# Gate logits of the recurrent mixer: a block of their own, or 16 more columns of the small key and value projection

## The chip, the cores and the metric

The kernel is written in Bass, with explicit semaphores, and runs on one core of a Trainium2 chip. The metric is the device time of one execution in microseconds (us). Engines are named as in the profile: PE is TensorE (matmuls and transposes), ACT is ScalarE, DVE is VectorE, POOL is GpSimd, SP issues most DMA transfers. Every engine works through its instructions in the order written; they wait for each other by semaphores.

## What is computed

Two model blocks follow each other on x of 512 tokens by 1024. The change lies in the second, a stack of two hybrid layers. Cut to what matters:

```python
def hybrid_layer(x, layer_idx, norm1_g, w_in, a_conv_w, a_gate_bias, ...):
    h = rms_norm(x, norm1_g)
    proj = jnp.einsum('bsd,de->bse', h, w_in)
    (aq, ak, av, ao, ag, bq, bk, bv, cq, ck, cv, dq, dk, dv, gl) = jnp.split(proj, points, axis=-1)
    y_a = mlstm_branch(aq, ak, av, ao, ag, a_conv_w, a_gate_bias, a_norm_g)
    y_b = gqa_branch(bq, bk, bv, b_qnorm_g, b_knorm_g)
...
def mlstm_branch(q, k, v, o, gates, conv_w, gate_bias, norm_g):
    qk = jax.nn.silu(centred_dwconv(jnp.concatenate([q, k], axis=-1), conv_w))
    q, k = jnp.split(qk, 2, axis=-1)
...
    g = (gates.astype(F32) + gate_bias.astype(F32)).reshape(bsz, s, 4, A_HEADS).transpose(2, 0, 3, 1)
    i_fwd, f_fwd, i_bwd, f_bwd = g[0], g[1], g[2], g[3]
    h_fwd = mlstm_scan(qh, kh, vh, i_fwd, jax.nn.log_sigmoid(f_fwd))
```

`ag` are the 16 gate logits per token (4 kinds by 4 heads), `aq` and `ak` the queries and keys of the first mixer (512 columns each), `bq` (512) the queries and `bk` and `bv` (128 each) the keys and values of the second.

## The kernel before

The big projections are a list of blocks (`ORDER2` names those of a layer): AQ, AG, BQ, BKV, AK, AV and so on. A block reads 1024 inputs in units of two chunks of 128, so AQ, BQ, BKV, AK and AV have four units each. AG, with `gates=True`, is one unit of eight chunks. Products are made exact enough by splitting weights and activations into a high and a low fp32r part, three matmuls for each product (`hH`, `hL`; `wH`, `wL`). The weights of a unit pass through:

- SP: `weight(u)` loads it to `wraw`, one of three slots, when DVE has finished the unit three before (`w_lo`).
- ACT: `split(u)` copies it to `wH` (line 1038) when PE has finished unit u - 2, since there are two slots.
- DVE: `split(u)` subtracts, which gives `wL` (line 1574), when ACT has finished, and releases PE by `w_lo`.
- PE: `group(b, i, t)` does unit i of block b for output bank t, 6 matmuls, and counts `groups`.

On ACT and DVE `dense(l, name, evac, between)` first splits the unit that follows the one PE starts, then calls `between(i)`, which holds other work of this stage, and after the block's last unit evacuates its banks. A "tok" block puts tokens on partitions, one bank per 128 tokens, banks 0 to 3; a "feat" block puts its columns there. Banks 0 to 3 serve all blocks in turn: the first matmul of a bank waits for `free[t]`, the evacuation of the block before. AG alone writes bank 5 (`GATE_BANK`): its 16 weight columns are laid out in a zeroed slot of 128 so that the four kinds of logits come out at partitions 0, 32, 64 and 96, as rows over the 512 tokens.

Other work of this stage, by its names: `conv(c)`, three DVE operations for the convolution of one head (lines 2262, 2263, 2265), `conv_tanh` on ACT (1380), `conv_silu(c)` on DVE (2272); `ag_evac`, the logits with their bias (2218 to 2223) and then exp and log on ACT (1385, 1386, each with a load of its function table); `gate_rows(0)` to `gate_rows(5)` on DVE, with four scans over the rows (2236, 2242); squares of BQ's rows on ACT (1406) and their sums on DVE (2319, 1724); eight small transposes of the finished rows on PE (951) and their copies (2335); and `rotate(t)`, the rotary embedding on DVE (2282 to 2293).

Of the kernel before, what the change touches and what calls it, by code (L numbers as in the profile page):

```python
# [26 lines left out]
P = 128  # L27
# [3 lines left out]
KD = D // P  # L31
# [38 lines left out]
class Block:  # L70


    def __init__(self, name, weight, row0, kchunks, col0, cols, orient, src="h", gates=False, order=None, by_tile=False, bank0=0):
# [7 lines left out]
        self.by_tile = by_tile  # L81

# [24 lines left out]
def block2_dense(l):  # L107
# [3 lines left out]
    out["AG"] = Block("AG", w, 0, KD, COL2["AG"], 16, "feat", gates=True)  # L111
    out["BKV"] = Block("BKV", w, 0, KD, COL2["BKV"], 256, "tok")
# [27 lines left out]
ORDER2 = (["AQ", "AG", "BQ", "BKV", "AK", "AV", "G00", "G01", "CQ", "AO", "CK",  # L140
# [159 lines left out]
def build(nc, a, out):  # L300
# [8 lines left out]
    with ctx:  # L309
# [74 lines left out]
        def view(t, off, shape):  # L384
# [24 lines left out]
        kraw = view(gflat, 2048, (NT, P))  # L409

# [43 lines left out]
            sq_ready ms_ready sd_ready conv_done conv_tanh merged_ready merged_hi merged_lo qk_ready row_abs row_log rows_ready rowt_done rowt_read mcol_ready  # L454
# [11 lines left out]
        def wsrc(b, k0, kn):  # L466
            name, _, l = b.weight.partition(":")
            w = a[name]
            w = w[int(l) if l else 0]
            return w[b.row0 + k0 * P:b.row0 + (k0 + kn) * P, b.col0:b.col0 + b.cols].rearrange(  # L470
                "(k p) n -> p k n", p=P)

        def raw_view(u):
            b, k0, kn, _ = units[u]
            return wraw[:, u % RAW_SLOTS, 0:kn * b.cols].rearrange("p (k n) -> p k n", k=kn)

# [5 lines left out]
        def gate_parts(u):  # L482

            b = units[u][0]
            if b.cols == 8:
                return [(0, 8, 0)]
            return [(0, 4, 0), (64, 4, 4), (32, 4, 8), (96, 4, 12)]
# [30 lines left out]
        def _(sp):  # L518
# [89 lines left out]
        def _(pe):  # L608
# [328 lines left out]
            for l in range(DEPTH):  # L937
# [6 lines left out]
                dense(L, "AG")  # L944
                dense(L, "BQ")
                dense(L, "BKV")

                pe.wait_ge(S["rows_ready"], l + 1)
                for t in range(NT):
                    for w, row in enumerate((row_w, row_m)):  # L950
                        mm = pe.transpose(bank[TP][:, (2 * t + w) * GATE_ROWS:(2 * t + w + 1) * GATE_ROWS],
                                          row[:, t * P:(t + 1) * P], ident[0:GATE_ROWS, 0:GATE_ROWS])
                mm.then_inc(S["rowt_done"], 1)
                dense(L, "AK")
# [58 lines left out]
        def _(act):  # L1013
# [8 lines left out]
            def split(u):  # L1022
# [4 lines left out]
                act.wait_ge(landed[u % RAW_SLOTS], 16 * (u // RAW_SLOTS + 1))  # L1027
# [331 lines left out]
            for l in range(DEPTH):  # L1359
# [15 lines left out]
                dense(L, "AG")  # L1375
# [5 lines left out]

                def rows_and_conv(i):
                    if i == 0:
                        act.wait_ge(S["row_abs"], n("row_abs"))
                        step(A(row_m, row_w, ACT.Exp, scale=-1.0))
                        A(row_m, row_m, ACT.Ln, bias=1.0).then_inc(S["row_log"], 1)
                    if i < 3:
                        conv_tanh(i)
                dense(L, "BQ", copy_to(lambda t: qraw[:, t, :]), between=rows_and_conv)

                def bkv_evac(b, t):
                    A(kraw[:, t, :], bank[t][:, 0:P], ACT.Copy)
                    A(v2b[:, t, :], bank[t][:, P:2 * P], ACT.Copy).then_inc(free[t], 1)
                def q_squares(i):

                    if i == 0:
                        conv_tanh(3)
                    if i == 1:
                        act.wait_ge(S["qk_ready"], 9 * l + 5)
                    if i in (1, 3):  # L1400
                        for t in (i - 1, i):
# [5 lines left out]
                dense(L, "BKV", bkv_evac, between=q_squares)  # L1407
                n("sq_taken", 2)

                def squares(i):  # L1410

                    if i == 0:
                        act.wait_ge(free[NT - 1], by_name[(L, "BKV")].nth[NT - 1] + 1)
# [132 lines left out]
        def _(dve):  # L1546
# [647 lines left out]
            for l in range(DEPTH):  # L2194
# [21 lines left out]
                def ag_evac(b, t):  # L2216

                    V.memset(row_b, 0.0)
                    V.tensor_scalar(row_i, bank[b.bank0][0:GATE_ROWS, :], g_bias[l][0:GATE_ROWS, 0:1], None, ALU.add)
                    V.tensor_scalar(row_f, bank[b.bank0][64:64 + GATE_ROWS, :], g_bias[l][0:GATE_ROWS, 1:2], None,  # L2220
                                    ALU.add).then_inc(free[b.bank0], 1)
                    evacuated(b, b.bank0)
                    V.scalar_tensor_tensor(out=row_w, in0=row_f, scalar=-1.0, in1=row_f, op0=ALU.mult,
                                           op1=ALU.max).then_inc(S["row_abs"], 1)
# [74 lines left out]

                V.memset(v1a[:, :, :, P:P + 1], 1.0).then_inc(S["qk_ready"], 1)  # L2300
                dense(L, "AG", ag_evac)
# [8 lines left out]
                def bkv_between(i):  # L2310
                    if i == 0:
                        conv_silu(3)
                    if i < 3:
                        gate_rows(3 + i)
                    if i in (2, 3):

                        for t in (2 * i - 4, 2 * i - 3):
# [4 lines left out]
                dense(L, "BKV", between=bkv_between)  # L2322

                def ak_between(i):
                    if i == 0:
# [4 lines left out]

                        dve.wait_ge(S["rowt_done"], l + 1)
                        rows_t = bank[TP][:, 0:8 * GATE_ROWS].rearrange("p (t w r) -> p t w r", t=NT, w=2)
                        for w, dst in ((0, wcol), (1, mcol)):
                            for d in range(2):
                                ins = V.tensor_copy(dst.rearrange("p (t d h) -> p t d h", t=NT, d=2)[:, :, d, :],
                                                    rows_t[:, :, w, 32 * d:32 * d + 4])
                        ins.then_inc(S["rowt_read"], 1)
                    else:
                        if i == 1:
                            dve.wait_ge(S["sd_ready"], n("sd_ready"))  # L2340
# [259 lines left out]
```

## Time and profile before

| what | value |
|---|---|
| median of three runs | 2569.94 us (2569.20 to 2570.21) |
| the profiled execution's own time | 2570.84 us |
| its span, first to last instruction | 2569.0 us |
| PE busy | 2534.7 us, 99% |
| DVE busy | 1475.4 us, 57% |
| ACT busy | 1098.1 us, 43% |
| mean granted clock of PE | 0.998 |

The busy times are averages over stages with different limits. The profile's page has a chain that ended last, followed back from the last instruction to what released each; where it runs over an engine, that engine's work sets the end. Times in the rows are from the span's start. Lines are those of the kernel before.

### The profile page before, as it was taken

How to read it: one execution, taken by the hardware profiler on the slowest of the kernel's cores; microseconds unless marked ns; L12 is line 12 of the kernel's file. 1: busy time of each engine (PE TensorE's matmuls, PEld its weight loads, DVE VectorE, ACT ScalarE, POOL GpSimd, SP SyncE). 2: the span in 40 equal slices, each digit the busy share in tenths (PEclk: the TensorE clock that was granted, in tenths of full speed). 3: DMA queues.
4: the chain of work that ended last, by engine and by line, in shares of the span. 5: the costliest groups of instructions: out<-in, count | busy, mean ns of one | idle time of the engine just before them, and what ended most of it. 6: DMA issues, size and time to landing. Idle time of an engine off the chain costs nothing.

```text
span 2569.0 us, 33044 instructions
## 1 busy us (share of the span) xinstructions
PE 2534.7 (99%) x12706; PEld 2108.2 (82%) x12706; DVE 1475.4 (57%) x2786; ACT 1098.1 (43%) x1929; POOL 35.2 (1%) x70
## 2 busy tenths in 40 slices
PE   8999999999999999999999999999999999999998
PEld 6888878788888887888888787888888887888887
DVE  6766768553546678644444586644447586544445
ACT  3436455333644556332222444335536473422223
POOL 0000000000000000000000000001000000000000
PEclk9999999999999999999999999999999999999999
DMA  4320223123313231233333232233132322333332
GB/s 147 90 66 22 82 63 103 50 83 99 91 58 96 80 90 57 69 112 99 98 97 93 82 92 65 66 97 111 47 93 69 97 72 79 94 99 99 96 94 89
DMA packets 118172, 217.54 MB, mean 85 GB/s; under 512 B 14080, under 2 KB 21552, under 8 KB 118016
## 3 DMA queue, kind: packets, MB, share of 16 engines
q1 hardware_dynamic: 114096, 201.60, 26.0%
q0 software_dynamic: 3776, 13.57, 2.0%
q8 instruction: 102, 1.67, 0.3%
q14 instruction: 54, 0.44, 0.1%
q10 hardware_dynamic: 144, 0.26, 0.0%
HBM read 211.20 MB, written 4.19 MB: 84 GB/s over the span
## 4 chain that ended last, share of the span: by engine, by line
PE 93%; DVE 4%; ACT 2%; issue 1%; DMA 0%; SPq 0%; ACTq 0%; DVEq 0%
PE bank L635 52%; PE bank L632 25%; PE bank L789 5%; PE bank L778 2%; PE bank L758 2%; PE bank L759 2%; PE bank L844 1%; PE bank L826 1%; PE bank L881 1%; PE bank L678 1%; DVE wL L1574 1%; DVE hL L1681 0%; PE bank L816 0%; DMA wraw<-in_w_in_dram 0%; ACT wH L1038 0%
## 5 line engine op out<-in xcount | busy, mean ns | idle before, releaser
L1574 DVE TENSOR_TENSOR wL<-wraw,wH 128x1024 fp32r<-128x1024 f32 (+1 forms) x388 | 460.0, 1186 | 646.1 <-ACT wH L1038 643.8
L1038 ACT ACTIVATE wH<-wraw 128x1024 fp32r<-128x1024 f32 (+1 forms) x388 | 398.2, 1026 | 887.5 <-PE bank L635 538.2
L635 PE MATMUL bank<-hH,wH 128*128 128x512 f32 x1720 | 690.9, 402 | 1.8 <-DVE wL L1574 0.8
L635 PE MATMUL bank<-hL,wH 128*128 128x512 f32 x1720 | 672.6, 391 | 0.0
L635 PE MATMUL bank<-hH,wL 128*128 128x512 f32 x1720 | 671.7, 391 | 0.0
L635 PEld LDWEIGHTS bank<-hH,wH 128*128 128x128 f32 x1720 | 323.7, 188 | 75.0 <-issue 8.9
L635 PEld LDWEIGHTS bank<-hL,wH 128*128 128x128 f32 x1720 | 323.5, 188 | 72.1 <-issue 7.7
L635 PEld LDWEIGHTS bank<-hH,wL 128*128 128x128 f32 x1720 | 323.2, 188 | 68.9
L632 PE MATMUL bank<-wH,hH 128*128 128x512 f32 (+1 forms) x736 | 283.0, 385 | 0.7 <-DVE wL L1574 0.7
L632 PE MATMUL bank<-wH,hL 128*128 128x512 f32 (+1 forms) x736 | 277.8, 377 | 0.0
L632 PE MATMUL bank<-wL,hH 128*128 128x512 f32 (+1 forms) x736 | 277.6, 377 | 0.0
L789 PE MATMUL bank<-set,sbufPT 128*128 128x64 f32 (+1 forms) x1184 | 157.4, 270 | 4.6 <-DVE ytok L1789 2.3
L632 PEld LDWEIGHTS bank<-wH,hH 128*128 128x128 f32 x736 | 139.5, 190 | 26.8 <-DVE wL L1574 1.6
L632 PEld LDWEIGHTS bank<-wL,hH 128*128 128x128 f32 x736 | 139.2, 189 | 25.7
L632 PEld LDWEIGHTS bank<-wH,hL 128*128 128x128 f32 x736 | 139.2, 189 | 24.0
L789 PEld LDWEIGHTS bank<-set,sbufPT 128*128 128x128 f32 x1184 | 147.4, 191 | 10.1 <-issue 8.2
L632 PE MATMUL bank<-wH,yH 128*128 128x512 f32 x352 | 137.3, 390 | 1.0 <-DVE yL L2502 1.0
L632 PE MATMUL bank<-wL,yH 128*128 128x512 f32 x352 | 137.0, 389 | 0.0
L632 PE MATMUL bank<-wH,yL 128*128 128x512 f32 x352 | 136.9, 389 | 0.0
L1196 ACT ACTIVATE sbufPT<-bank 128x512 f32<-128x512 f32 (+2 forms) x192 | 94.6, 493 | 38.9 <-PE bank L778 37.8
L1782 DVE RECIPROCAL small<-small 128x1 f32<-128x1 f32 x192 | 31.1, 162 | 128.9 <-PE bank L789 127.3
L635 PE MATMUL bank<-yH,wH 128*128 128x512 f32 x256 | 100.4, 392 | 0.9 <-ACT yH L1115 0.5
(334 smaller groups left out, 3126.2 us busy)
## 6 DMA issues: line engine op xcount, KB each, us to landing
wraw<-in_w_in_dram SPq DMA_DIRECT2D x180, 512.0 KB, 3.6
wraw<-in_w_ffn_down_dram SPq DMA_DIRECT2D x44, 512.0 KB, 3.5
wraw<-in_w_ffn_gate_dram SPq DMA_DIRECT2D x40, 512.0 KB, 3.6
wraw<-in_w_ffn_up_dram SPq DMA_DIRECT2D x40, 512.0 KB, 3.6
wraw<-in_w_out_dram SPq DMA_DIRECT2D x24, 512.0 KB, 3.5
wraw<-in_w_up_a_dram SPq DMA_DIRECT2D x8, 512.0 KB, 3.5
wraw<-in_w_up_b_dram SPq DMA_DIRECT2D x8, 512.0 KB, 3.5
wraw<-in_w_up_c_dram SPq DMA_DIRECT2D x8, 512.0 KB, 3.5
```

Source lines behind the costliest of these rows:

```text
L632: mm = pe.matmul(bank[t][:, 0:b.cols], act_part[:, k, t * P:(t + 1) * P], w_part[:, kk, :], start=first, stop=last)
L635: mm = pe.matmul(bank[b.bank0 + t][:, :], w_part[:, kk, t * P:(t + 1) * P], act_part[:, k, :], start=first, stop=last)
L678: mm = pe.transpose(dst[:, t * P:(t + 1) * P], src[:, t, k * P:(k + 1) * P], ident[:, :])
L758: pe.matmul(dst[:, 0:kmax], q_split[slot][:, tok], k_twice[slot][:, keys], start=True, stop=False)
L759: mm = pe.matmul(dst[:, 0:kmax], q_split[slot][:, tok], k_low[slot][:, keys], start=False, stop=kind != "fox")
L778: mm = pe.transpose(bank[TP][:, c * P:(c + 1) * P], sbufS[:, y % 3, c * P:(c + 1) * P], ident[:, :])
L789: mm = pe.matmul(bank[PV][:, 0:w], sbufPT[:, y % 2, c * P:(c + 1) * P], (nat_values(it["t"], c) if kind == "nat" else v[:, c, :])[:, c0:c0 ...
L826: pe.matmul(bank[SC + pair % 2][:, :], k1[:, h, j * P:(j + 1) * P], q1[:, h, :], start=True, stop=True).then_inc(S["qk_done"], 1)
L1038: A(wH[:, u % W_SLOTS, 0:width], wraw[:, u % RAW_SLOTS, 0:width], ACT.Copy).then_inc(S["w_hi"], 1)
L1196: A(sbufPT[:, y % 2, 0:it["kmax"]], bank[TP][:, 0:it["kmax"]], ACT.Copy).then_inc(S["ptev"], 1)
L1574: V.tensor_tensor(wL[:, u % W_SLOTS, 0:width], wraw[:, u % RAW_SLOTS, 0:width], wH[:, u % W_SLOTS, 0:width].bitcast(F32), ALU.subtract).th ...
L1782: then(V.reciprocal(r, total))
```

## The change

AG is no longer a block. BKV becomes 272 columns wide: its own 256 and, beside them, AG's 16, loaded by a second transfer per unit. BKV moves ahead of BQ, to where AG stood. Its 16 logit columns come out per token; ACT copies them, as one more small copy per bank, into `gate_tok`, which is zeroed before and has them at columns 0, 32, 64 and 96, and after BQ's first unit PE turns the four tiles of tokens into rows in bank 5 by four transposes. `logits_evac` then does what `ag_evac` did. The work between the units is shifted accordingly: convolutions 0 to 2 now stand in BKV, exp and log of the rows and the logits' evacuation in BQ's second unit, `gate_rows` in BQ's third and fourth, all squares and sums in AK's first, and the eight transposes of rows after AK's first unit.

```diff
-    out["AG"] = Block("AG", w, 0, KD, COL2["AG"], 16, "feat", gates=True)
-    out["BKV"] = Block("BKV", w, 0, KD, COL2["BKV"], 256, "tok")
+    out["BKV"] = Block("BKV", w, 0, KD, COL2["BKV"], 256, "tok", beside=(COL2["AG"], 16))
...
-ORDER2 = (["AQ", "AG", "BQ", "BKV", "AK", "AV", "G00", "G01", "CQ", "AO", "CK",
+ORDER2 = (["AQ", "BKV", "BQ", "AK", "AV", "G00", "G01", "CQ", "AO", "CK",
...
-                sp.dma_start(raw_view(u), wsrc(b, k0, kn)).then_inc(landed[u % RAW_SLOTS], 16)
+                at_col = 0
+                for piece, (_, width) in zip(wsrc(b, k0, kn), b.parts):
+                    sp.dma_start(raw_view(u)[:, :, at_col:at_col + width], piece).then_inc(landed[u % RAW_SLOTS], 16)
+                    at_col += width
...
+                def logit_rows(i):
+
+                    if i == 0:
+                        evacuated(B("BKV")[0])
+                        for t in range(NT):
+                            mm = pe.transpose(bank[GATE_BANK][0:SPLIT_ROWS, t * P:(t + 1) * P],
+                                              gate_tok[:, t, 0:SPLIT_ROWS], ident[:, :])
+                        mm.then_inc(S["logits_done"], 1)
+                dense(L, "BQ", between=logit_rows)
...
+                def bkv_evac(b, t):
+                    if t == 0:
+                        act.wait_ge(S["pad_zero"], l + 1)
+                    A(kraw[:, t, :], bank[t][:, 0:P], ACT.Copy)
+                    A(gate_tok[:, t, :].rearrange("p (b a r) -> p a b r", b=2, a=2)[:, :, :, 0:4],
+                      bank[t][:, 2 * P:2 * P + 16].rearrange("p (a b r) -> p a b r", a=2, b=2), ACT.Copy)
+                    A(v2b[:, t, :], bank[t][:, P:2 * P], ACT.Copy).then_inc(free[t], 1)
+
+                def first_convs(i):
+                    if i >= 1:
+                        conv_tanh(i - 1)
+                dense(L, "BKV", bkv_evac, between=first_convs)
...
+                def bkv_between(i):
+                    if i >= 1:
+                        conv(i - 1)
+                    if i >= 2:
+                        conv_silu(i - 2)
+                dense(L, "BKV", between=bkv_between)
 
                 def bq_between(i):
-                    conv(i)
-                    if i >= 1:
-                        conv_silu(i - 1)
-                        gate_rows(i - 1)
+                    if i == 0:
+                        conv(3)
+                    if i < 2:
+                        conv_silu(2 + i)
+                    if i == 1:
+                        logits_evac()
+                    for stage in {2: (0, 1), 3: (2, 3, 4, 5)}.get(i, ()):
+                        gate_rows(stage)
```

The first place is ACT, in the first hybrid layer, from the evacuation of AQ (four copies from the banks) on. Line 1038 (1059 in the changed kernel) is a weight split, 1380 (1400) a `conv_tanh`. Before:

```order
L1056 ACTIVATE set<-bank 128x512 [waits groups] x4
L1038 ACTIVATE wH<-wraw 128x1024 [waits groups,landed1]
L1038 ACTIVATE wH<-wraw 128x1024 [waits groups,landed2]
L1385 ACT_TABLE_LOAD
L1385 ACTIVATE ytok<-ytok 36x512 [waits row_abs]
L1386 ACT_TABLE_LOAD
L1386 ACTIVATE ytok<-ytok 36x512 [waits act_step]
L1380 ACT_TABLE_LOAD
L1380 ACTIVATE sbufPT<-sbufS 128x512 [waits conv_done]
L1038 ACTIVATE wH<-wraw 128x1024 [waits groups,landed0]
```

Now, at the same place:

```order
L1077 ACTIVATE set<-bank 128x512 [waits groups] x4
L1059 ACTIVATE wH<-wraw 128x544 [waits groups,landed1]
L1059 ACTIVATE wH<-wraw 128x544 [waits groups,landed2]
L1400 ACT_TABLE_LOAD
L1400 ACTIVATE sbufPT<-sbufS 128x512 [waits conv_done]
L1059 ACTIVATE wH<-wraw 128x544 [waits groups,landed0]
L1400 ACTIVATE sbufPT<-sbufS 128x512 [waits conv_done]
L1059 ACTIVATE wH<-wraw 128x1024 [waits groups,landed1]
L1400 ACTIVATE sbufPT<-sbufS 128x512 [waits conv_done]
L1405 ACTIVATE gbuf<-bank 128x128 [waits pad_zero,groups]
L1406 ACTIVATE gbuf<-bank 128x2x2x4
L1408 ACTIVATE set<-bank 128x128
```

The convolutions' tanhs now stand between the splits of BKV's units (544 columns are two chunks of 272), and the last of three stands between the split of BQ's unit 0 and the evacuation of BKV, whose first bank is freed by the last row shown.

The second place is DVE, from AK's second unit on; line 2319 (2346) and 1724 (1745) are the sums of squares, 2335 (2360) the copies of the turned rows, 1574 (1595) a weight split, 2341 (2364) and 2282 (2303) the start of the first rotation. Before:

```order
L1574 TENSOR_TENSOR wL<-wraw,wH 128x1024 [waits w_hi]
L2319 TENSOR_REDUCE small<-sbufS 128x8 [waits sq_ready] x2
L1574 TENSOR_TENSOR wL<-wraw,wH 128x1024 [waits w_hi]
L1724 TENSOR_REDUCE small<-sbufPT 128x8 [waits sq_ready]
L2329 TENSOR_SCALAR small<-small 128x40 [waits dve_step]
L2335 COPY small<-bank 128x4x4 [waits rowt_done]
L2335 COPY small<-bank 128x4x4 x3
L1574 TENSOR_TENSOR wL<-wraw,wH 128x1024 [waits w_hi]
L2341 RECIPROCAL small<-small 128x40 [waits sd_ready]
L2282 TENSOR_TENSOR gbuf<-gbuf,tab 128x512 [waits dve_step]
```

Now:

```order
L2271 TENSOR_SCALAR ytok<-ytok 36x512
L1595 TENSOR_TENSOR wL<-wraw,wH 128x1024 [waits w_hi]
L2346 TENSOR_REDUCE small<-sbufS 128x8 [waits sq_ready] x4
L1745 TENSOR_REDUCE small<-sbufPT 128x8 [waits sq_ready]
L2352 TENSOR_SCALAR small<-small 128x40 [waits dve_step]
L1595 TENSOR_TENSOR wL<-wraw,wH 128x1024 [waits w_hi]
L2360 COPY small<-bank 128x4x4 [waits rowt_done]
L2360 COPY small<-bank 128x4x4 x3
L2364 RECIPROCAL small<-small 128x40 [waits sd_ready]
L2303 TENSOR_TENSOR gbuf<-gbuf,tab 128x512 [waits dve_step]
```

The last row operation of the gates (2271) now stands directly before the split of AK's unit 1, all sums stand between the splits of units 1 and 2, and the copies stand behind unit 2's.

## Rows read from the trace of the kernel before

**Rows 1.** The page: busy time by engine, and the chain that ended last
```profile
PE 2534.7 (99%) x12706; PEld 2108.2 (82%) x12706; DVE 1475.4 (57%) x2786; ACT 1098.1 (43%) x1929; POOL 35.2 (1%) x70
...
PE 93%; DVE 4%; ACT 2%; issue 1%; DMA 0%; SPq 0%; ACTq 0%; DVEq 0%
```

**Rows 2.** The chain in order of time, 355 to 440 us: start, length, what
```profile
366.27 0.48 DVE gbuf L2218
...
393.94 6.01 PE bank L632 x48
...
433.43 1.75 PE bank L678 x16
```

**Rows 3.** Timeline of PE: first matmuls of AG, BQ, BKV, BKV's unit 1, AV's unit 2
```profile
360.50 0.39 PE L635 MATMUL bank<-hH,wH 128*128 128x512 f32 x1
...
365.94 0.39 PE L632 MATMUL bank<-wH,hH 128*128 128x512 f32 x1
...
387.70 0.28 PE L632 MATMUL bank<-wH,hH 128*128 128x256 f32 x1
...
390.57 0.28 PE L632 MATMUL bank<-wH,hH 128*128 128x256 f32 x1
...
434.93 0.48 PE L632 MATMUL bank<-wH,hH 128*128 128x512 f32 x1
```

**Rows 4.** Timeline of ACT: start, duration, line, tiles, idle before and its releaser
```profile
366.20 1.06 ACT L1038 ACTIVATE wH<-wraw 128x1024 fp32r<-128x1024 f32 x1 [3.90 <-PE bank L635]
...
368.82 0.63 ACT L1385 ACTIVATE ytok<-ytok 36x512 f32<-36x512 f32 x1 [0.26 <-DVE ytok L2223]
...
371.42 1.28 ACT L1380 ACT_TABLE_LOAD   x1
...
377.55 0.63 ACT L1380 ACTIVATE sbufPT<-sbufS 128x512 f32<-128x512 f32 x1 [3.26 <-DVE sbufS L2265]
...
383.17 0.62 ACT L1038 ACTIVATE wH<-wraw 128x512 fp32r<-128x512 f32 x1
...
399.17 0.25 ACT L1392 ACTIVATE gbuf<-bank 128x128 f32<-128x128 f32 x1
399.33 0.26 ACT L1393 ACTIVATE set<-bank 128x128 f32<-128x128 f32 x1
```

**Rows 5.** Timeline of DVE: splits, a convolution, two scans, a sum of squares
```profile
374.32 1.23 DVE L1574 TENSOR_TENSOR wL<-wraw,wH 128x1024 fp32r<-128x1024 f32 x1 [2.43 <-ACT wH L1038]
375.46 0.48 DVE L2262 TENSOR_SCALAR sbufS<-set,small 128x512 f32<-128x512 f32 x1
...
376.77 0.75 DVE L2265 SCALAR_TENSOR_TENSOR sbufS<-set,small,sbufS 128x511 f32<-128x511 f32 x1
...
385.60 0.69 DVE L1574 TENSOR_TENSOR wL<-wraw,wH 128x512 fp32r<-128x512 f32 x1
...
390.70 2.45 DVE L2242 TENSOR_TENSOR_SCAN ytok<-ytok 4x512 f32<-4x512 f32 x2
...
402.72 0.68 DVE L1724 TENSOR_REDUCE small<-sbufPT 128x8 f32<-128x512 f32 x1
```

**Rows 6.** Timeline of DVE: splits of AK's units 2 and 3, AV's 1 and 2
```profile
407.41 1.23 DVE L1574 TENSOR_TENSOR wL<-wraw,wH 128x1024 fp32r<-128x1024 f32 x1 [3.34 <-ACT wH L1038]
...
413.36 1.23 DVE L1574 TENSOR_TENSOR wL<-wraw,wH 128x1024 fp32r<-128x1024 f32 x1
...
424.38 1.23 DVE L1574 TENSOR_TENSOR wL<-wraw,wH 128x1024 fp32r<-128x1024 f32 x1
...
433.59 1.23 DVE L1574 TENSOR_TENSOR wL<-wraw,wH 128x1024 fp32r<-128x1024 f32 x1 [1.65 <-ACT wH L1038]
```

**Rows 7.** Busy time by window; the granted clock follows the POOL column
```profile
184.88:188.30 3.42, 3.42 (x9) 2.65 (x9) 1.38 (x2) 0.85 (x5) 0.00 (x0) 0.50 0.01 3
...
329.50:332.80 3.30, 0.35 (x4) 0.11 (x2) 2.72 (x11) 2.97 (x10) 0.00 (x0) 1.00 0.00 0
```

**Rows 8.** DMA issues of one size: queue, kind, count, size, us to landing
```profile
wraw<-in_w_in_dram SPq DMA_DIRECT2D x2, 64.0 KB, 2.2
```

More of the change, by code:

```diff
@@ L70, with __init__ @@
 class Block:
-    def __init__(self, name, weight, row0, kchunks, col0, cols, orient, src="h", gates=False, order=None, by_tile=False, bank0=0):
+    def __init__(self, name, weight, row0, kchunks, col0, cols, orient, src="h", gates=False, order=None, by_tile=False, bank0=0,
+                 beside=None):
         self.name, self.weight, self.row0, self.kchunks = name, weight, row0, kchunks
@@ L81, in __init__ @@
         self.by_tile = by_tile
+        self.parts = [(col0, cols)]
+        if beside:
+            self.parts.append(beside)
+            self.cols += beside[1]
 def block1_dense():
@@ L409, in build @@
         kraw = view(gflat, 2048, (NT, P))
+        gate_tok = view(gflat, 3072, (NT, P))
         qs, ks, bb = view(set1, 0, (2, SEQ)), view(set1, 1024, (2, SEQ)), view(set1, 2048, (2, SEQ))
@@ L475, in raw_view @@
             return wraw[:, u % RAW_SLOTS, 0:kn * b.cols].rearrange("p (k n) -> p k n", k=kn)
+        landed_at, parts_seen = [], [0] * RAW_SLOTS
+        for u, (b, _, _, _) in enumerate(units):
+            parts_seen[u % RAW_SLOTS] += len(b.parts)
+            landed_at.append(16 * parts_seen[u % RAW_SLOTS])
         def w_views(u):
@@ L482, in gate_parts @@
         def gate_parts(u):
[L484 to L487, printed above, removed]
+            return [(0, units[u][0].cols, 0)]
         fox_side = side_groups([by_name[(0, "UV")], by_name[(0, "AZ")]], done=1, idle=FOX_IDLE)
@@ L943, in _, with row_columns @@
                 normed(L, "AQ", by_name[(l, ffn_order()[-1] if l else "O1")], late_right=l == 0)
-                dense(L, "AG")
-                dense(L, "BQ")
                 dense(L, "BKV")
[L948 to L954, printed above, removed]
+                def logit_rows(i):
[6 more added lines that the diff above has]
+                dense(L, "BQ", between=logit_rows)
+                def row_columns(i):
+                    if i == 0:
+                        pe.wait_ge(S["rows_ready"], l + 1)
+                        for t in range(NT):
+                            for w, row in enumerate((row_w, row_m)):
+                                mm = pe.transpose(bank[TP][:, (2 * t + w) * GATE_ROWS:(2 * t + w + 1) * GATE_ROWS],
+                                                  row[:, t * P:(t + 1) * P], ident[0:GATE_ROWS, 0:GATE_ROWS])
+                        mm.then_inc(S["rowt_done"], 1)
+                dense(L, "AK", between=row_columns)
                 def b_transposes(i):
@@ L1386, in rows_and_conv, with squares @@
                         A(row_m, row_m, ACT.Ln, bias=1.0).then_inc(S["row_log"], 1)
-                    if i < 3:
-                        conv_tanh(i)
                 dense(L, "BQ", copy_to(lambda t: qraw[:, t, :]), between=rows_and_conv)
[L1391 to L1394, printed above, removed]
+                def squares(i):
                     if i == 0:
-                        conv_tanh(3)
-                    if i == 1:
                         act.wait_ge(S["qk_ready"], 9 * l + 5)
-                    if i in (1, 3):
-                        for t in (i - 1, i):
+                        for t in range(NT):
                             if t >= 2:
@@ L1406, in q_squares @@
                             A(sbufS[:, t % 2, :], qraw[:, t, :], ACT.Square).then_inc(S["sq_ready"], 1)
[L1407 to L1413, printed above, removed]
+                        n("sq_taken", 2)
                         A(sbufPT[:, 0, :], gflat[:, 2048:2560], ACT.Square).then_inc(S["sq_ready"], 1)
@@ L2214, in _, with logits_evac @@
                        () if l else [(t, gained[:, t, :]) for t in (1, 2, 3)])
-                def ag_evac(b, t):
+                def logits_evac():
                     V.memset(row_b, 0.0)
[L2219 to L2222, printed above, removed]
+                    dve.wait_ge(S["logits_done"], l + 1)
+                    V.tensor_scalar(row_i, bank[GATE_BANK][0:GATE_ROWS, :], g_bias[l][0:GATE_ROWS, 0:1], None, ALU.add)
+                    then(V.tensor_scalar(row_f, bank[GATE_BANK][64:64 + GATE_ROWS, :], g_bias[l][0:GATE_ROWS, 1:2], None,
+                                         ALU.add))
                     V.scalar_tensor_tensor(out=row_w, in0=row_f, scalar=-1.0, in1=row_f, op0=ALU.mult,
```

39 lines of the change are left out of this document (17 added, 22 removed).

## The prediction, made before the changed kernel ran

> **What bounds the kernel now.** I read the page first: TensorE (PE) is busy for 99% of the span and holds 93% of the chain that ended last [rows 1]. So whatever shortens its stream counts, as long as nothing behind it becomes late. Therefore I read next, for the stretch that the change rewrites, the chain in order of time and the timelines of PE, ScalarE (ACT) and VectorE (DVE). In the first hybrid layer the chain leaves PE at about 366 us, runs over small ACT and DVE operations, and only returns to PE at 393.94 [rows 2], although PE is hardly ever idle there. The reader is to see that three engines run here at nearly the same pace, and that PE is only just ahead. All times below are of this layer; the second has the same code.
>
> **What the change takes off PE.** AG is the 24 matmuls from 360.50 to 365.94: 5.44 us, 0.227 us each at 512 columns [rows 3]. A quarter of BKV is 24 matmuls of 256 columns in 390.57 - 387.70 = 2.87 us, 0.120 us each. So 256 columns cost 0.107 us, 16 cost 0.0067, and BKV's 96 matmuls grow by 0.64 us; a unit of BKV takes 3.04 us and all of it 12.16. Four transposes of 128 columns are added; 16 of them take 1.75 us [rows 2], so these take 0.45, 0.6 with the switches. Net -4.2 us per layer, -8.4 in all. By PE alone the profiled execution would go from 2570.84 to 2562.4.
>
> **What comes in its place, first wait.** Before, AG's 5.44 us and BQ's 21.8 us lay between AQ and BKV, and the convolutions of the queries (`conv`, `conv_tanh`, `conv_silu`) stood between BQ's weight splits, one per 5.44 us. Now they stand between BKV's, one per 3.04 us. Both engines run in order, and a unit needs ACT's half of the split, then DVE's. The pieces: ACT's split takes 0.63 at 512 columns and 1.06 at 1024, so 0.66 at 544; DVE's 0.69 and 1.23, so 0.73 [rows 4, 5]. A convolution takes 376.77 + 0.75 - 375.46 = 2.06 [rows 5]; the tanh (0.63) starts 0.02 after it. On both engines an independent next instruction starts 0.09 before the last one ends (399.33 against 399.17 + 0.25, 375.46 against 374.32 + 1.23), so ACT's next starts 0.54 after the tanh's start [rows 4, 5]. ACT's split can start 0.26 after PE's first matmul of the next unit (366.20 against 365.94) [rows 3, 4]. With t = 0 at PE's start of BKV's unit 0:
> Unit 2's split: ACT 3.30 to 3.96, DVE 4.00 to 4.73. Convolution 0 on DVE: 4.65 to 6.71. The tanh needs it, so ACT is free for unit 3's split at 7.28 instead of 6.34; the table load of 1.28 [rows 4] has no wait before it and fits into ACT's idle time. Unit 3: ACT to 7.94, DVE to 8.71, PE wants it at 9.12. No wait yet.
> Convolution 1: 8.62 to 10.68. ACT is free at 11.25; it splits BQ's unit 0 (1024 columns) until 12.31, DVE until 13.58. PE has ended BKV at 12.16.
> Convolution 2: 13.49 to 15.55. Behind it, in ACT's order, stand a tanh and only then BKV's evacuation, and BQ writes the same banks. ACT comes to it at 16.12; three small copies at about 0.16 from start to start [rows 4] free bank 0 at 16.75. PE waits from 12.16 to 16.8: **4.6 us**. Behind it wait all later matmuls. Nothing covers this, since AG, the one block with a bank of its own, is gone. The layer is now at -4.2 + 4.6 = +0.4. Bounds of this wait: with weights alone (if bank 0 came free in time) it is 13.6 - 12.2 = 1.4; if every gate copy of 16 elements took 0.6, as a 512-column one does, it is 5.1.
>
> **Second wait.** The evacuation ends at 17.8; splits and convolution 3 follow: BQ's unit 1 on DVE until 20.1, convolution until 22.1, unit 2's split on ACT until 23.7, on DVE until 25.0, the last `conv_silu` until 25.5. Only now come the logits: four DVE operations as in AG's evacuation, where they began at 366.27 [rows 2] and released ACT's exp at 368.82 [rows 4], 2.5 us, to 28.0. ACT's exp, table load and log take 371.42 - 368.82 = 2.6 [rows 4], to 30.6; unit 3's split follows them, to 32.8 on DVE, and PE wants it at 33.7. Then DVE alone: two row operations (I take 0.65 each, from the reduction's 0.68 over as many columns), two scans of together 2.45 [rows 5], AK's unit 0 (to 37.7), two more scans and five row operations of 0.4 to 0.7 (5.1 together), AK's unit 1 (to 44.1, PE wants it at 45.2), five reductions of 0.68 [rows 5] and their scaling, four of which lay in BKV and AK's first split before, to 47.5. The root on ACT and its split end at 48.9. So DVE starts AK's unit 2 at 49.1, where before it was 407.41 - 360.50 = 46.9 [rows 6]: 2.2 us late. The four copies of the turned rows now stand behind this split, 0.4 more. From there to AV's unit 2 the order is unchanged, with one rotation per unit, at a pace of 5.51 us (424.38 - 413.36 is 11.02 for two units [rows 6]), so DVE makes nothing good, and PE's 5.44 can't either. In front of AV's unit 2 DVE's split began at 433.59 and PE at 434.93, with its transposes as cover [rows 3, 6]; that moves by 2.6, and with the roundings of this sum against the first wait's I take **+2.8 us per layer**, between 2.2 (the copies hidden) and 3.3. PE's own gain is all spent: it waits about 0.7 us at AK's unit 3 and 2.2 at AV's unit 2 besides the 4.6. Two layers: +5.6.
>
> **Edits at nothing.** The gate weights now come as four small transfers beside BKV's instead of one of 64 KB, which landed in 2.2 us [rows 8]. SP issues each when the slot three units back has been split, so issue and landing lie under PE's work on two units, over 6 us; without that cover a landing of 2.2 us would be paid, once. The `gate_tok` memset (about the 0.48 of one over 512 columns [rows 2]) lies under AQ's last unit. AG's two memsets, its four-part splits and its transfer go away, all under AQ. Turning the logits needs all four BKV banks at 17.8, and PE asks at 22.2.
>
> **The clock.** The granted clock is full in nearly the whole span, but 0.50 for 3.4 us from 184.88, directly behind a stretch of sparse 64-column matmuls, and not at all around PE's 3.0 us wait at 329.5 to 332.8 [rows 7]. A wait of 4.6 us lies beyond what the trace shows. At the lower level (1.2 GHz) a stretch of 3.4 us holds half the matmuls, a loss of up to 1.7 us. ACT's split of BQ's unit 2 has 0.8 us of slack against PE, so 0.9 of it goes on into the second wait. I put the likeliest at one fall in the two layers: +0.9. The Trainium skill (TensorE: Matmul & The Clock Gate, Why this matters for your kernels) says that idle gaps between bursts of matmuls bring the clock down; by it both layers would pay, +1.8, which is the rival below; the 3.0 us wait of this trace does not decide it.
>
> **Sum.** 5.6 + 0.9 = +6.5 on 2570.84, which lies 0.9 above the median of the runs; on the median 2569.94 it gives **2576.4 us**.
>
> **Rivals.**
> (a) Both layers pay for the clock, and PE's slower matmuls lengthen the second wait by the full 1.7 each: 2569.9 + 5.6 + 3.4 = 2579. For it: a wait longer than any in the trace. Against it: the 3.0 us wait left the clock alone. Chance 0.2.
> (b) The second wait doesn't come: the chain behind the logits keeps up with PE, because the row operations find gaps that I count as filled. Then only the first wait stands, +0.4 per layer: 2570.7. For it: AK's unit 1 is 1.1 us ahead in my sum. Against it: unit 2 is not, and the rotations leave no gap. Chance 0.16.
> (c) Faster: BKV's splits stay ahead of PE, and its evacuation too. It decides itself at one point, the loop of split, convolution and tanh: 0.66 + 0.04 + 0.65 + 2.06 + 0.57 = 4.0 us against PE's 3.04 per unit. Only if it took no more than 3.04 would 2561.5 come out. A convolution would have to run in 1.1 us instead of 2.06. Chance 0.07.
> (d) My forecast, at most one fall of the clock: 2574.4 to 2578. Chance 0.57.
>
> **Range and chances.** 2571 to 2580: it leaves out (c), half of (b) and a little above (a). My case alone is 2574 to 2578. About 0.2% (5.1 us) is what a measurement tells from no change; slower by more is (a) and nearly all of (d), 0.73; within is (b) and the lower edge of (d), 0.20; faster is 0.07.
>
> **What the changed profile would show.** PE's matmuls of BKV with 272 columns at 0.127 us; then a wait of about 4.6 us in front of BQ, ended by ACT's last evacuation copy of bank 0, with DVE's split of BQ's unit 0 over 3 us earlier. Waits on DVE's splits at AK's unit 3 (0.7) and AV's unit 2 (over 2). ACT idle before each `conv_tanh` between BKV's splits. AV's unit 2 some 77.2 us after BKV's start, where it was 74.4 after AG's. If the wait before BQ is under 3 us, or the AV wait is missing, the forecast is wrong; if the matmuls directly behind the wait are 0.43 apart, the clock fell.

## The result, and the profile after

| | us |
|---|---|
| changed kernel, median of 6 runs | 2580.77 (2579.43 to 2583.13) |
| kernel before, beside it, 6 runs | 2570.64 (2569.20 to 2572.92) |
| ratio | 1.004, 95% interval 1.003 to 1.005 |
| span of the profiled execution | 2579.5 (before 2569.0) |

Slower by 10.1 us, where 6.5 was forecast (2576.4 us, in a range of 2571 to 2580). The page of the changed kernel, in the lines that answer to [rows 1]:

```profile
PE 2533.2 (98%) x12666; PEld 2106.3 (82%) x12666; DVE 1472.5 (57%) x2776; ACT 1095.6 (42%) x1927; POOL 35.2 (1%) x70
...
PE 90%; DVE 6%; ACT 2%; issue 1%; DMA 0%; SPq 0%; ACTq 0%; DVEq 0%
```

PE has less to do, as the change wants, but its share of the chain fell from 93% to 90%, and DVE's rose from 4% to 6%. The timeline of PE in the first hybrid layer shows where (start, duration, line, tiles; in brackets the idle time before it and what ended it):

```profile
361.54 0.28 PE L642 MATMUL bank<-wH,hH 128*128 128x272 f32 x1
361.66 0.30 PE L642 MATMUL bank<-wH,hL 128*128 128x272 f32 x1
...
373.37 0.29 PE L642 MATMUL bank<-wL,hH 128*128 128x272 f32 x1
378.18 0.77 PE L642 MATMUL bank<-wH,hH 128*128 128x512 f32 x1 [4.52 <-ACT set L1408]
378.74 0.63 PE L642 MATMUL bank<-wH,hL 128*128 128x512 f32 x1
379.17 0.63 PE L642 MATMUL bank<-wL,hH 128*128 128x512 f32 x1
...
384.29 0.40 PE L642 MATMUL bank<-wL,hH 128*128 128x512 f32 x1
384.53 0.39 PE L642 MATMUL bank<-wH,hH 128*128 128x512 f32 x1
...
386.60 0.60 PE L961 MATMUL bank<-ident,gbuf 128*100 128x128 f32 x4
...
421.17 0.50 PE L645 MATMUL bank<-hH,wH 128*128 128x512 f32 x1 [0.43 <-DVE wL L1595]
...
437.76 1.91 PE L688 MATMUL bank<-ident,gbuf 128*128 128x128 f32 x16
441.40 0.51 PE L642 MATMUL bank<-wH,hH 128*128 128x512 f32 x1 [1.73 <-DVE wL L1595]
```

The matmuls of 272 columns come every 0.125 us. Then PE waits 4.52 us for bank 0, and 24 matmuls of BQ's unit 0 start after it. The first fourteen or so are 0.43 apart, the rest 0.23. Two shorter waits follow, in front of AK's unit 3 and AV's unit 2. The granted clock (the column before the last two) says what the 0.43 is:

```profile
370.00:373.66 3.66, 3.65 (x30) 3.43 (x28) 2.65 (x5) 1.50 (x2) 0.00 (x0) 1.00 0.46 143
373.66:378.18 4.52, 0.00 (x1) 0.03 (x1) 3.73 (x5) 1.26 (x8) 0.00 (x0) 0.92 0.39 116
...
382.50:384.00 1.50, 1.50 (x5) 1.13 (x4) 1.46 (x3) 0.52 (x1) 0.00 (x0) 0.50 0.89 238
...
385.50:387.00 1.50, 1.50 (x11) 1.23 (x9) 0.00 (x0) 0.14 (x1) 0.00 (x0) 1.00 0.00 0
...
1497.55:1500.50 2.95, 2.95 (x7) 2.38 (x8) 0.88 (x1) 2.04 (x10) 0.00 (x0) 0.51 0.00 0
1500.50:1503.50 3.00, 3.00 (x14) 2.47 (x14) 2.85 (x5) 0.64 (x1) 0.00 (x0) 1.00 0.47 129
```

The clock went to its lower level at the end of the wait, and PE's matmuls ran at it for 6 us in layer 1 and 3 in layer 2. ACT and DVE stand around the wait in the order that the prediction laid out. ACT first:

```profile
372.16 0.63 ACT L1400 ACTIVATE sbufPT<-sbufS 128x512 f32<-128x512 f32 x1 [2.76 <-DVE sbufS L2286]
372.69 1.04 ACT L1059 ACTIVATE wH<-wraw 128x1024 fp32r<-128x1024 f32 x1
377.00 0.63 ACT L1400 ACTIVATE sbufPT<-sbufS 128x512 f32<-128x512 f32 x1 [3.26 <-DVE sbufS L2286]
377.53 0.26 ACT L1405 ACTIVATE gbuf<-bank 128x128 f32<-128x128 f32 x1
377.69 0.18 ACT L1406 ACTIVATE gbuf<-bank 128x16 f32<-128x16 f32 x1
377.75 0.28 ACT L1408 ACTIVATE set<-bank 128x128 f32<-128x128 f32 x1
...
438.51 0.63 ACT L1400 ACTIVATE sbufPT<-sbufS 128x512 f32<-128x512 f32 x1 [10.03 <-DVE sbufS L2286]
439.05 1.04 ACT L1059 ACTIVATE wH<-wraw 128x1024 fp32r<-128x1024 f32 x1
```

ACT sits 3.26 us at a tanh while BKV's four full banks stand behind it. DVE had finished the weights of BQ's unit 0 at 374.99, 3.2 us before PE started; what ACT waited for was DVE's convolution, which ended at 376.96:

```profile
373.77 1.22 DVE L1595 TENSOR_TENSOR wL<-wraw,wH 128x1024 fp32r<-128x1024 f32 x1 [1.04 <-ACT wH L1059]
...
376.21 0.75 DVE L2286 SCALAR_TENSOR_TENSOR sbufS<-set,small,sbufS 128x511 f32<-128x511 f32 x1
```

In the last two rows of ACT the same pattern returns unforeseen: ten idle microseconds at a tanh, with the weight split that PE needs for AV's unit 2 queued behind it.

To account for the 10.1 us I measure one stretch per layer: from PE's first matmul of the small block that follows AQ to PE's first of AV's unit 2. Before, it is 434.93 - 360.50 = 74.43, and the same in layer 2. In the changed kernel it is 441.40 - 361.54 = 79.86 and 1559.26 - 1480.91 = 78.35. The two grew by 5.43 and 3.92, together 9.35. The two profiled spans differ by 10.5; 1.04 of that lies ahead of the layers (361.54 against 360.50), where the start of this stretch scatters in the profiled executions below from 358.5 to 363.9 us. Part of the 1.04 is the clock again. Before the hybrid layers PE has a wait of 2.96 us that both kernels share, the "3.0 us wait" of [rows 7]. In the trace before, the clock stayed full behind it; in the trace of the changed kernel it fell there too, the twelve transposes behind it took 2.82 us instead of 1.84, and PE's first matmul behind them (336.25, in the kernel before 335.19) came 0.68 later, counted from the first transpose. First the row of before, then that of after with its window:

```profile
332.81 1.84 PE L692 MATMUL bank<-ident,merged 128*128 128x128 f32 x12 [2.96 <-DVE merged L1640]
```

```profile
333.19 2.82 PE L702 MATMUL bank<-ident,merged 128*128 128x128 f32 x12 [2.96 <-DVE merged L1661]
333.19:336.25 3.06, 2.83 (x13) 2.46 (x13) 2.40 (x7) 1.48 (x4) 0.00 (x0) 0.50 0.00 0
```

BQ's unit 0 (from its first matmul to unit 1's, with the four transposes of the logits) took 8.78 us in layer 1 and 7.26 in layer 2.

### The profile page after: what moved, and what is told of

Its sections match the earlier page's. It is cut to its first block, busy times and chain, and to the rows that moved or that the text cites. A ratio compares the mean times of both kernels' runs of the same rounds, so it can differ in the third digit from the quotient of the medians.

```text
span 2579.5 us, 32952 instructions
## 1 busy us (share of the span) xinstructions
PE 2533.2 (98%) x12666; PEld 2106.3 (82%) x12666; DVE 1472.5 (57%) x2776; ACT 1095.6 (42%) x1927; POOL 35.2 (1%) x70
## 4 chain that ended last, share of the span: by engine, by line
PE 90%; DVE 6%; ACT 2%; issue 1%; DMA 0%; SPq 0%; ACTq 0%; DVEq 0%
PE bank L645 50%; PE bank L642 24%; PE bank L799 5%; PE bank L788 2%; PE bank L768 2%; PE bank L769 2%; PE bank L854 1%; DVE wL L1595 1%; PE bank L836 1%; PE bank L891 1%; ACT wH L1059 1%; PE bank L688 1%; DVE gbuf L2309 0%; DVE hL L1702 0%; PE bank L826 0%
## 5 line engine op out<-in xcount | busy, mean ns | idle before, releaser
L642 PE MATMUL bank<-wH,hH 128*128 128x512 f32 (+2 forms) x736 | 285.6, 388 | 12.5 <-ACT set L1408 9.1
L642 PE MATMUL bank<-wH,hL 128*128 128x512 f32 (+2 forms) x736 | 279.7, 380 | 0.0
L642 PE MATMUL bank<-wL,hH 128*128 128x512 f32 (+2 forms) x736 | 279.3, 380 | 0.0
```

What stands on the lines that cost most here:

```text
L642: mm = pe.matmul(bank[t][:, 0:b.cols], act_part[:, k, t * P:(t + 1) * P], w_part[:, kk, :], start=first, stop=last)
```

## Experiments

Every kernel below is the changed one with one edit, unless it says otherwise. "AV2" is the stretch just defined, from the profiled execution; it repeats within 0.05 us where the clock does, so it tells small effects apart that the medians do not. Ratios are to the kernel before, run beside them.

**Filling the wait.** Does the half clock cost time, and is the wait its cause? PE gets matmuls to do whose results nobody reads:

```diff
                 dense(L, "BKV")
+                for _ in range(18):
+                    pe.matmul(bank[GATE_BANK][:, :], hH[:, 0, 0:P], hH[:, 0, :], start=True, stop=True)
```

> The changed kernel, with 18 matmuls of 512 columns more on PE between BKV and BQ, into bank 5 from operands that are there anyway (about 18 x 0.227 = 4.1 us per layer). They add work and take none away; their results are not read. The PE wait in front of BQ was 4.52 us in both layers, so they lie inside it. Theory (the long wait lets the clock fall, and what BQ's first unit then loses, 2.98 us in layer 1 and 1.46 in layer 2 of the trace after, goes on to the end but for about 0.7 of slack in each): the clock stays full, BQ's unit 0 takes 5.8 us in both layers, and the time falls by about 2.9 us, from 2580.8 to 2577.9. Rival (DVE's chain in the second half sets the end anyway, and swallows the clock's loss): BQ's unit 0 is faster, the waits behind it are longer by as much, and the time stays at 2580.8. Second rival (the half clock has nothing to do with the wait): the unit stays slow and the time stays.

2575.21 us, ratio 1.0014 (1.0005 to 1.0023). The wait is now 0.40 us, and BQ's unit 0 takes 5.92 and 5.88:

```profile
378.27:384.00 5.73, 5.73 (x26) 4.69 (x27) 3.59 (x5) 2.46 (x11) 0.00 (x0) 1.00 0.21 50
```

AV2 is 77.01 and 77.00. So 18 useless matmuls per layer made the kernel 5.6 us faster by the medians. In the traces the clock had cost 79.86 - 77.01 = 2.85 in layer 1 and 1.35 in layer 2, together 4.2, and that is all that unit 0 had lost (8.78 - 5.92 = 2.86 and 7.26 - 5.88 = 1.38): no slack swallowed any. The other 1.4 us of the 5.6 do not show in this pair of traces; what a fall costs and the time ahead of the layers both vary from run to run. Both rivals fall, and so does my 0.7 us of slack.

The same with `range(7)`:

> As the kernel with 18 filling matmuls per layer, but with 7 (1.6 us), so that about 2.9 us of the wait are left, as long as the wait at 329.5 us of the trace before, behind which the clock stayed full. If the length of the wait decides: the clock stays full in both layers and the time is that of the full filling, 2577.9. If any idle gap of some microseconds brings the clock down: BQ's unit 0 loses 1.5 to 3 us again and the time is 2579 to 2581.

2575.25 us, ratio 1.0016 (1.0007 to 1.0025), AV2 77.01 and 77.00. Behind waits of 2.90 and 2.89 us the clock stayed full in both layers of this execution; layer 1:

```profile
372.98:375.88 2.90, 0.01 (x1) 0.03 (x1) 2.22 (x4) 1.18 (x7) 0.00 (x0) 1.00 0.63 177
375.88:378.00 2.12, 2.12 (x9) 1.78 (x10) 0.04 (x1) 2.05 (x10) 0.00 (x0) 1.00 0.01 5
```

And with `range(4)`:

> The changed kernel with 4 filling matmuls per layer instead of 7 or 18 (0.9 us of work), which leaves about 3.6 us of the PE wait in front of BQ, between the 2.9 us behind which the clock stayed full and the 4.5 us behind which it fell in both layers of each run. If the clock falls: BQ's unit 0 takes 7.3 to 8.8 us instead of 5.9. If it does not, 5.9, and AV's unit 2 comes 77.0 us after BKV's start. I expect the fall (0.6).

One run, 2580.42 us. With 3.60 us of wait the clock fell in both layers, unit 0 took 8.40 and 8.72, and AV2 was 79.47 and 79.79. The filling had saved nothing, since unit 0 lost 2.48 and 2.84 us. Layer 1:

```profile
372.85:376.45 3.60, 0.01 (x1) 0.03 (x1) 2.91 (x5) 1.18 (x7) 0.00 (x0) 0.78 0.47 145
376.45:379.00 2.55, 2.55 (x6) 2.07 (x7) 0.48 (x1) 2.03 (x10) 0.00 (x0) 0.50 0.00 2
```

**The first wait.** One tanh is moved behind the evacuation:

```diff
                 def first_convs(i):
-                    if i >= 1:
+                    if i in (1, 2):
                         conv_tanh(i - 1)
...
                     if i == 0:
+                        conv_tanh(2)
                         conv_tanh(3)
```

> The changed kernel with one move on ACT: the tanh of convolution 2 stands behind the evacuation of BKV instead of ahead of it. Theory (the first wait is ACT standing at that tanh, with the evacuation queued behind it): bank 0 comes free at once, and PE waits about 1.5 us for the weight split of BQ's unit 0 instead of 4.5 for the bank; the clock stays full; everything behind, which starts from PE's transposes of the logits, moves with it. 3.0 less per layer, and about 2.9 for the clock: 2580.8 to about 2571.7. Rival (the DVE chain of the second half takes it back): only the first stretch is shorter, the waits at AK's unit 3 and AV's unit 2 grow by 3 us, and the time is 2578 or more. Second rival (the evacuation itself with its four more small copies is late): the wait shrinks by under 1 us, 2579.

2569.69 us, ratio 0.9995 (0.9986 to 1.0004): level with the kernel before, and 2 us better than the 2571.7 expected. The wait is 1.40 us and is now for the weights; AV2 is 74.23 in both layers, 2.78 less than at full clock, of the 3.12 that the wait gave up. The rival that DVE takes it back got only the 0.3 that the wait at AK's unit 3 grew by (AK's unit 2 took 6.37 us until unit 3 began, instead of 6.04). The evacuation's own copies were not the matter. Without the 3.1 us that this one tanh added to the wait, and without the clock's fall behind it, the change costs nothing against the kernel before; it gains nothing either, since waits of 1.40, 0.65 and 1.73 us are left.

**The loop in BKV.** All four tanhs one unit later, so that none stands ahead of a split that doesn't need it:

```diff
                 def first_convs(i):
-                    if i >= 1:
-                        conv_tanh(i - 1)
+                    if i >= 2:
+                        conv_tanh(i - 2)
...
                 def rows_and_conv(i):
-                    if i == 0:
-                        conv_tanh(3)
+                    if i < 2:
+                        conv_tanh(2 + i)
...
                 def bkv_between(i):
+                    if i == 3:
+                        conv_silu(0)
                     if i >= 1:
                         conv(i - 1)
-                    if i >= 2:
-                        conv_silu(i - 2)
...
                     if i == 0:
+                        conv_silu(1)
                         conv(3)
-                    if i < 2:
-                        conv_silu(2 + i)
                     if i == 1:
+                        conv_silu(2)
                         logits_evac()
+                        conv_silu(3)
```

> The changed kernel with the first mixer's tanhs of convolutions 0 to 3 one unit later on ACT (each behind the weight split that it stood ahead of), and DVE's conv_silu with them; DVE's convolutions stay between the same splits. Theory (the loop of ACT's split, DVE's split, convolution and tanh is what is slower than PE's 3.04 us per unit; with the tanh behind the next split ACT and DVE overlap): no unit of BKV and no bank is late, the PE wait before BQ goes below 0.5 us (it was 4.5, and 1.4 with only the last tanh moved), the clock stays full. AV's unit 2 then comes about 72.5 us after BKV's start (77.0 in the changed kernel at full clock, 74.2 with only the last tanh moved, 74.4 in the kernel before), and the time is about 2570.4 - 2 x 2 = 2566. Rival (DVE is the limit from here on, so what PE no longer waits for before BQ comes back at AK's unit 3 and AV's unit 2): the first wait is gone but AV's unit 2 stays at 74.2, and the time is that of the run with only the last tanh moved, 2569.7.

2567.75 us, ratio 0.9990 (0.9981 to 0.9999), AV2 72.24 in both layers (theory 72.5, rival 74.2). PE now goes from BKV into BQ without a wait. The median is 1.8 above the forecast 2566, within the scatter of its ten runs (2563.85 to 2569.81).

**The second wait.** Two questions: is DVE late here, and is that all? First more work for DVE:

```diff
-                        group_sums(st40[:, 32:40], sbufPT[:, 0, :], 8)
+                        for _ in range(4):
+                            group_sums(st40[:, 32:40], sbufPT[:, 0, :], 8)
```

> The changed kernel with the last sum of squares made four times instead of once (same result): three more DVE reductions per layer, 0.72 us each from start to start, 2.2 us, between the splits of AK's units 1 and 2. Theory (from the logits on DVE has no slack against PE, so each microsecond there moves AV's unit 2): the waits at AK's units 2 and 3 grow, and AV's unit 2 comes 1.9 to 2.2 us later, 79.0 after BKV's start at full clock (77.0 without them). Rival (DVE has gaps here, and only the tanh in AV's unit 1 delays it): less than 0.7 us later.

One run, 2583.49 us. AV2 is 81.55 and 80.88; less what unit 0 lost to the clock (8.56 - 5.92 and 7.91 - 5.92) it is 78.91 and 78.89, 1.9 more than without the sums, of the 2.2 us that were added. DVE has indeed almost no slack between the logits and AV's unit 2. Then, in the changed kernel again, ACT's tanh of convolution 4 moved:

```diff
                     if i == 1:
+                        conv_tanh(4)
                         for k in range(4):
...
-                    conv_tanh(i)
+                    if i >= 1:
+                        conv_tanh(4 + i)
                 dense(L, "AV", ...
```

> The changed kernel with one move on ACT in AV: the tanh of convolution 4 stands behind the weight split of AV's unit 2 instead of ahead of it. In the trace after, ACT is idle before that tanh, and its split of AV's unit 2 stands behind it. Theory (the second wait has two parts: DVE comes late with convolution 4, and then the round over ACT, tanh and split, is put on top, about 1.75 us): the wait in front of AV's unit 2 goes from 1.73 to about 0, and the time falls by 2 x 1.75 = 3.5, to 2577.3. Rival (DVE alone sets the pace through this stretch, as my prediction said): its split of AV's unit 2 can't start earlier than convolution 4 ends, it moves by less than 0.5, and the time falls by less than 1, to 2580.

2578.55 us, ratio 1.003 (1.0019 to 1.004). AV2 is 77.94 and 77.39, and 75.27 and 75.28 without the clock's loss (8.59 and 8.03 against 5.92): 1.73 less per layer, as expected. (The median, over eight runs from 2574.66 to 2580.71, fell by 2.2 instead of 3.5; the mean granted clock of these runs varied between 0.993 and 0.996.) ACT's split of AV's unit 2 now runs over six microseconds earlier in the stretch, and PE goes on at once behind its transposes. First ACT, then PE:

```profile
430.81 1.06 ACT L1059 ACTIVATE wH<-wraw 128x1024 fp32r<-128x1024 f32 x1 [3.98 <-PE bank L642]
436.81 0.63 ACT L1400 ACTIVATE sbufPT<-sbufS 128x512 f32<-128x512 f32 x1 [4.94 <-DVE sbufS L2288]
```

```profile
436.10 1.91 PE L688 MATMUL bank<-ident,gbuf 128*128 128x128 f32 x16
437.97 0.50 PE L642 MATMUL bank<-wH,hH 128*128 128x512 f32 x1
```

So the prediction's view that DVE sets the pace here was half of it: DVE came late to convolution 4, and then the detour over ACT was put on top.

**Together.** The edits of the last two sections in one kernel:

> The two moves together: the tanhs of convolutions 0 to 3 one unit later, and the tanh of convolution 4 behind the split of AV's unit 2, which by itself took 1.73 us per layer off. Theory (two separate waits, so the gains add): AV's unit 2 at about 70.7 us after BKV's start, against 74.4 in the kernel before, and 2570.4 - 2 x 3.7 = 2563. If the two gains overlap: 2565 to 2566.

2562.50 us, ratio 0.9973 (0.9962 to 0.9984), AV2 70.51 in both layers. The gains add: 77.0 - 4.77 - 1.73 = 70.5. This kernel is faster than the changed one and than the kernel before. One more move on ACT:

```diff
                 def rows_and_conv(i):
...
-                    if i == 1:
+                    if i == 2:
                         act.wait_ge(S["row_abs"], n("row_abs"))
```

> The two moves together (2562.5 us), and one more on ACT: exp and log of the gate rows stand behind the split of BQ's unit 3 instead of ahead of it. ACT waited there for DVE's rows with the split queued behind it, and DVE then waited for the split. Theory (from the logits on DVE has no slack, and this takes about 0.4 us of its idle time away): the wait at AK's unit 3 goes, AV's unit 2 comes 70.1 us after BKV's start instead of 70.5, and the time is 0.8 less, 2561.7. Rival: DVE needs the log sooner than the split, so nothing is gained, 2562.5 or more.

2561.04 us, ratio 0.9963 (0.9949 to 0.9977), AV2 69.78. It took 0.73 off per layer, more than the 0.4 expected: the wait at AK's unit 3 is gone (AK's unit 2 takes 5.44). The median of five runs is 1.5 below that of the kernel with two moves, which agrees with 2 x 0.73, though the intervals overlap; the stretch is what shows it. PE waits nowhere in the stretch now, and the layer's gain over before is 74.43 - 69.78 = 4.65 us.

**Controls on the kernel before.** First the move of the tanh of convolution 4, with the same edit:

> The kernel before with the same single move on ACT in AV: the tanh of convolution 4 behind the split of AV's unit 2. It asks whether part of what the two moves gave the changed kernel was to be had without the change. Theory (before, PE did not wait there: DVE's split ended under the 16 transposes in front of AV's unit 2): no change, 2570.3, and AV's unit 2 at 74.4 us after AG's start. Rival (the split was on the path there too): up to 1.7 us per layer less, 2567.

2570.23 us, ratio 1.0000 (0.9991 to 1.0009), AV2 74.43 and 74.44. Nothing: the last tanh hurt only once DVE was late.

And three quarters of AG taken away (the logits are then those of a quarter of the inputs):

```diff
-    out["AG"] = Block("AG", w, 0, KD, COL2["AG"], 16, "feat", gates=True)
+    out["AG"] = Block("AG", w, 0, 2, COL2["AG"], 16, "feat", gates=True)
```

> The kernel before, with a quarter of AG: its block reads 2 of the 8 chunks, so 6 matmuls instead of 24, 1.36 us instead of 5.44, and a quarter of its weight split; the logits are those of a quarter of the inputs, and all else stays where it was. It asks what AG's PE time is worth by itself. By PE's stream alone: 2 x 4.08 less, 2570.4 to 2562.2. Theory (AG also covers the evacuation of AQ on ACT, behind which the split of BQ's first unit stands): PE waits about 1.8 us before BQ, and 2.3 per layer is left of the gain: 2565.9. If DVE's chain of convolutions and rows sets the pace of the whole stretch: under 1 us per layer, 2569.

2565.97 us, ratio 0.9984 (0.9975 to 0.9994). The wait in front of BQ is there, 1.54 us for the weights:

```profile
364.99 0.39 PE L635 MATMUL bank<-hH,wL 128*128 128x512 f32 x1
366.91 0.50 PE L632 MATMUL bank<-wH,hH 128*128 128x512 f32 x1 [1.54 <-DVE wL L1574]
```

AG's first matmul is at 363.86 and AV's unit 2 at 435.67, 71.81, and the same in layer 2: 2.62 of the 4.08 us came through. AG was cover for ACT's evacuation of AQ as well as work.

## Why the prediction was wrong, point by point

| per layer, us | predicted | measured |
|---|---|---|
| PE's own work | -4.2 | -4.65 in the last version, where no wait is left; 0.3 of it is the wait that the kernel before had until 393.94 [rows 2] |
| first wait | 4.6 | 4.52 |
| order and weights, all, at full clock | +2.8 | 77.01 - 74.43 = +2.58 |
| clock, both layers together | +0.9 | 2.85 + 1.35 = +4.2 |

The mechanism was right: the chain of split, convolution and tanh, the bank behind the tanh, the late DVE. With t = 0 at BKV's start the steps of the sum came out within 0.2 us: unit 3's split on ACT at 7.28 (368.75 - 361.54 = 7.21), PE's start of BQ at 16.8 (378.18 - 361.54 = 16.64); and, in the kernel with the wait filled, exp at 28.0 (389.61 - 361.62 = 27.99), DVE's split of AK's unit 2 at 49.1 (49.12) and AV's unit 2 at 77.2 (77.01). The waits at AK's unit 3 and AV's unit 2 were 0.43 and 1.73, where I wrote 0.7 and over 2. Of the edits put at nothing, the small transfers cost nothing that shows: ACT's splits of BKV's units start behind PE or behind its own instruction before, none behind a transfer. Without the clock the forecast would have been 2575.5, and the filled kernel ran in 2575.2.

The step that failed is the clock's term, "I put the likeliest at one fall in the two layers: +0.9". It measured 4.2, more than four times as much. The clock fell in both layers, in every profiled execution whose wait was 3.6 us or more. A fall cost PE 1.4 to 2.9 us and not "a loss of up to 1.7 us": the 3.4 us of [rows 7], behind sparse matmuls, were no bound for the stretch behind a pause. And nothing of it was absorbed. The "0.8 us of slack" was a slip: by my own steps PE leaves BQ's unit 0 at 16.8 + 5.44, ACT may start its split 0.26 later, at 22.5, and is free for it at 22.64. They are level, and in the filled kernel, too, ACT's split (at 384.11, 22.49) comes straight behind the tanh. Of the 4.3 us between 2576.4 and 2580.8 the clock's term is 3.3; the waits at full clock came out 0.4 lower than forecast, the kernel before is at 2570.6 by its six runs and was at 2569.9 by the three that the forecast started from, which is 0.7; the last 0.7 is not in the two stretches (in the profiled execution the fall behind the shared wait of 2.96 us is of that size).

Two readings under that term were wrong as well. "A wait of 4.6 us lies beyond what the trace shows": the trace of the kernel before begins with a wait of PE of 7.43 us, and the 512-column matmuls that follow it ran 0.43 apart until 16 us, as they do at the lower level, and 0.23 apart from 18 us on. (The granted clock itself is on record only from 17.6 us on.) A start is not a pause in a busy stream, but it was the one longer wait at hand, and it spoke for the fall:

```profile
7.43 1.11 PE L692 MATMUL bank<-ident,merged 128*128 128x128 f32 x4 [7.43 <-DMA small<-in_norm_gT_dram]
...
14.52 0.63 PE L635 MATMUL bank<-hL,wH 128*128 128x512 f32 x1
14.95 0.63 PE L635 MATMUL bank<-hH,wH 128*128 128x512 f32 x1
```

And the 3.0 us wait was evidence from one execution. All 13 profiled executions of this document have this wait, with 2.96 us; the clock stayed full behind it in ten and fell in three (the changed kernel, the one with 18 filling matmuls, and the one with a quarter of AG). That it had not fallen in the trace at hand was chance.

Of the rivals, (a) named what happened, both layers paying in full. It was given 0.2 and 2579, with the same 1.7 per layer (+3.4, and not the +1.8 that stands under the clock); with the measured losses it comes to 2579.7 by the sum, and the kernel ran in 2580.8. (b) fell: the waits behind the logits are there, and more sums made them longer. (c) needed a loop of 3.04 us per unit; with the tanhs moved out of the loop its condition was met by another way, and the kernel became faster than before. The last version, with two more moves, came near its 2561.5 (2561.0).

## What to carry to other kernels

A block that looks like overhead can be the cover for its neighbours' latency. Before removing one, lay out what each in-order engine does in that time, and give each wait on another engine the place behind the work that doesn't need it: three such moves, none of which changes any work, turned 0.4% slower into 0.4% faster. When a sum contains a pause of PE as long as those behind which the clock fell here (2.96 us and more), price the slow matmuls behind it as a term with its own two ends, do not take one execution in which the clock held as evidence, and check whether a few idle matmuls would fill the pause.

## What the runs showed of the hardware

- In front of BQ the granted clock stayed full behind waits of 1.40 and 2.90 us, in both layers, and fell to its lower level behind waits of 3.60 and 4.52 us, in both layers of all four profiled kernels that had them. Behind the wait of 2.96 us ahead of the hybrid layers it went both ways: full in ten profiled executions, at its lower level in three. So the length of a wait did not decide by itself.
- Behind the same wait of 4.5 us the loss in BQ's first unit was not the same: 2.86 and 1.38 in the changed kernel, 2.67 and 2.15, and 2.64 and 2.03 in two others (against 5.92 and 5.88 in the same layers of the filled kernel), so between 6 and 14 matmuls at 0.43 apart. Behind the 3.60 us it was no less: 2.48 and 2.84. The Trainium skill (TensorE: Matmul & The Clock Gate, What's actually happening) says that the number of slow matmuls at the start of a kernel varies from run to run of the same kernel; here, behind a wait, it varies between two layers of one execution as well.
- Scatter that is no part of the change: ahead of the hybrid layers the kernel with a quarter of AG came 3.4 us later than the kernel before (363.86 against 360.50), in a place that neither edit touches. 0.7 of it is the fall behind the wait of 2.96 us. For the rest, its trace has the clock at the lower level for more of the stretch from 185 to 205 us (windows; the columns are length and PE busy, granted clock, DMA share, GB/s):

```profile
190.00:195.00 5.00, 5.00 (x22) 0.70 0.01 3
195.00:200.00 5.00, 5.00 (x17) 0.50 0.00 0
200.00:205.00 5.00, 5.00 (x23) 0.78 0.00 0
```

In the kernel before, the same windows have 1.00, 0.66 and 1.00. That is why stretches, and not spans, are compared above.
